# Depthwise convolution by four token phases in column groups of 32, and retention's gate projections inside the attention loop

**Trace summary.** One profiled execution on the slowest core, in us unless ns is written; L12 is line 12 of the kernel. 1 busy time (PEld: TensorE's weight loads), 2 busy tenths in 40 slices (PEclk: granted clock), 3 DMA queues, 4 the chain that ended last, 5 costly groups with the idle time before them and its releaser, 6 DMA issues.

```text
span 897.6 us, 13464 instructions; the slowest of 8 cores (887.0 to 897.6 us)
## 1 busy us (share of the span) xinstructions
PE 815.2 (91%) x4864; PEld 369.7 (41%) x4864; DVE 338.8 (38%) x537; ACT 293.4 (33%) x497; POOL 108.8 (12%) x140
## 2 busy tenths in 40 slices
PE   1169899999999799999999989999999999999995
PEld 0123444444444344444444444444444444444442
DVE  2247465545622111221145655645642121211133
ACT  4144251575721111131134225156661111111121
POOL 1010343000000010001110052300000000001100
PEclk9579999999999999999999999999999999999998
DMA  8997877694747769319989194848085735328993
GB/s 190 154 216 126 126 127 117 97 141 95 106 72 121 126 113 168 66 33 155 154 140 165 24 168 88 148 78 152 2 141 95 131 56 94 57 41 130 158 178 140
DMA packets 32509, 105.22 MB, mean 117 GB/s; under 512 B 2240, under 2 KB 2752, under 8 KB 32192
## 3 DMA queue, kind: packets, MB, share of 16 engines
q0 software_dynamic: 26688, 91.82, 62.9%
q1 hardware_dynamic: 5760, 12.55, 4.2%
HBM read 190.94 MB, written 5.24 MB: 219 GB/s over the span
## 4 chain that ended last, share of the span: by engine, by line
PE 75%; DMA 14%; DVE 4%; ACT 3%; issue 3%; SPq 0%; POOL 0%; DVEq 0%; ACTq 0%; POOLq 0%
PE ps L435 39%; PE ps L716 17%; DMA wring<-w_ada 9%; PE ps L541 5%; PE ps L683 4%; PE ps L487 3%; DMA xT_sb<-xT 3%; PE ps L424 1%; DMA wring<-w_rq 1%; PE ps L416 1%; ACT hT L767 1%; PE ps L442 1%; PE ps L563 1%; ACT sqb L754 1%; ACT L873 1%
## 5 line engine op out<-in xcount | busy, mean ns | idle before, releaser
L435 PE MATMUL ps<-hT,wring 128*128 128x512 bf16 x1984 | 444.6, 381 | 12.3 <-DMA wring<-w_rk 7.7
L435 PEld LDWEIGHTS ps<-hT,wring 128*128 128x128 bf16 x1984 | 192.7, 98 | 248.1 <-issue 22.9
L716 PE MATMUL ps<-arena,wring 128*128 128x512 bf16 x704 | 152.6, 379 | 0.0
L1228 DVE TENSOR_TENSOR arena<-ps,arena 128x512 bf16<-128x512 f32 x88 | 60.9, 692 | 229.9 <-PE ps L435 229.1
L956 ACT ACTIVATE arena<-ps 128x512 f32<-128x512 f32 x88 | 52.5, 597 | 245.3 <-PE ps L435 245.3
L716 PEld LDWEIGHTS ps<-arena,wring 128*128 128x128 bf16 x704 | 68.9, 98 | 83.1
L1218 DVE SCALAR_TENSOR_TENSOR xT_sb<-ps,mod,xT_sb 128x512 f32<-128x512 f32 x64 | 48.0, 750 | 141.3 <-PE ps L716 116.8
L754 ACT ACTIVATE sqb<-xT_sb 128x512 bf16<-128x512 f32 x80 | 47.6, 621 | 117.5 <-DVE xT_sb L1218 109.1
L541 PE MATMUL ps<-arena,wring 128*128 128x512 bf16 x248 | 59.0, 380 | 0.0
L683 PE MATMUL ps<-yTm,wring 128*128 128x512 bf16 x256 | 57.6, 379 | 0.0
L416 PE MATMUL ps<-wring,silu_c 128*32 128x128 bf16 x768 | 17.2, 239 | 44.4 <-DMA wring<-w_ada 44.3
(11 more groups left out here) (132 smaller groups left out, 526.4 us busy)
## 6 DMA issues: line engine op xcount, KB each, us to landing
wring<-w_ada POOLq DMA_DIRECT2D x24, 1024.0 KB, 14.8
wring<-w_ffi POOLq DMA_DIRECT2D x22, 1024.0 KB, 10.8
wring<-w_ffo POOLq DMA_DIRECT2D x32, 704.0 KB, 8.0
xT_sb<-xT SPq DMA_DIRECT2D x16, 256.0 KB, 11.6
wring<-w_wo POOLq DMA_DIRECT2D x4, 1024.0 KB, 13.1
yT<-xT_sb SPq DMA_DIRECT2D x16, 256.0 KB, 3.9
wring<-w_dg POOLq DMA_DIRECT2D x4, 992.0 KB, 17.9
wring<-w_rk POOLq DMA_DIRECT2D x2, 1024.0 KB, 20.5
```

Of the source, the lines that this page charges most:

```text
L435: ins = e.matmul(pst[:], lhsT=wv_kt(kt), rhs=hT[:, kt, HS[half]], start=(kt == 0), stop=(kt == 7))
L716: ins = e.matmul(pst[:], lhsT=wv[:, j, :], rhs=act[:, j, HS[half]], start=(j == 0), stop=(j == 21))
L1228: e.tensor_tensor(out=act[:, j, HS[half]], in0=big.of('Up', l, j, half)[:], in1=sgt[:, n % 2, :], op=ALU.mult).then_inc(big.by_dve.mark('U ...
```

**Starting point.**

| what | before |
|---|---|
| time, median of 3 runs | 900.53 us (898.69 to 901.21) |
| the profiled execution | 899.15 us, span 897.6 us on its slowest core |
| spans of the 8 cores | 887.0 to 897.6 us |
| TensorE busy | 815.2 us (91%), 4864 matmuls |
| VectorE busy | 338.8 us (38%) |
| ScalarE busy | 293.4 us (33%) |
| GpSimd busy | 108.8 us (12%) |
| DMA moved | 105.22 MB, mean 117 GB/s |
| chain that ended last | TensorE 75%, DMA 14%, VectorE 4%, ScalarE 3%, issue 3% |

**Task.**

```python
def _conformer_conv(a, dw, b, ln_g, ln_b, pw):
    a1, a2 = jnp.split(a, 2, axis=-1)
    h = a1 * jax.nn.sigmoid(a2)
    h = lax.conv_general_dilated(h, dw[:, None, :].astype(h.dtype), window_strides=(1,),
                                 padding=[(CONV_W // 2, CONV_W // 2)],
                                 dimension_numbers=('NWC', 'WIO', 'NWC'),
                                 feature_group_count=GROUP_W) + b
    hf = h.astype(F32)
    mu = jnp.mean(hf, axis=-1, keepdims=True)
    var = jnp.mean(jnp.square(hf - mu), axis=-1, keepdims=True)
    hn = (hf - mu) * lax.rsqrt(var + EPS) * ln_g.astype(F32) + ln_b.astype(F32)
    return jax.nn.silu(hn).astype(a.dtype) @ pw
...
    # in _retention; on is the normalized read-out of both directions
    return jax.nn.silu(g) * on, jnp.stack([s_f, s_b], axis=1)
...
    # in the main function, for each layer l
    mod_lat = (jax.nn.silu(c) @ w_ada[l] + b_ada[l])[:, None, :]
```

**Change tried.** The convolution's projections no longer give 128 channels by 512 tokens. `pe_conv_block` computes 32 channels for each of the four token phases (token = 4t + f), phase f in column group f, with hT read at a stride of four tokens. hcp then has, on its partitions, 4 phases by 32 channels, and along its free axis 8 channel blocks, 4 segments and 64 steps with a border of 4. A tap is now a 128 by 32 weight that mixes four input phases into one output phase; for the four output phases 8, 9, 9 and 8 shifts are wanted, 34 in all, for each of four channel blocks, which lie in the four column groups. `act_conv_out` puts the phases back in token order. The taps run in chunks 0 to 3 of the attention loop; in chunks 4 to 7 the loop now has the projections of retention's gate (`sg`), which stood in `pe_gated`. Three modulation rows of layer 1 (4, 5 and 6) move into the FFN of layer 0, row 6 of layer 0 moves to chunk 3 of the loop, and the others there follow. The ring's slots are 4352 wide and dealt out in another order; lnb and sqc become one buffer cb for each half, and sg lies in a part of sqb.

```diff
+FFN_MODS = FIRST_MODS + (4, 5, 6)
+LATE_MODS = ((6, 7, 8, 9), (7, 8, 9))
+
+TAP0 = (-4, -4, -4, -3)
+NTAP = (8, 9, 9, 8)
 MODS = [(l, cc) for l in range(DEPTH) for cc in FIRST_MODS + tuple(range(4, 12))]
 H1_AT = (3, 0)
 UNITS = [(s, h, half) for half in range(2) for s in range(2) for h in range(4)]
...
+        sg = sqb[:, 4:8, :].rearrange("p (t h) c -> p t (h c)", t=2)
...
-                if u in (10, 13):
+                if l == 0 and u in (10, 13):
                     pe_mod(e, l, 4 + (u - 10) // 3)
...
+        def pe_conv_block(e, l, name, q):
+
+
+            cv = wview(('conv', l))
+            pst = big.take(e, name, l, q)
+            for b in range(2):
+                c0 = (256 if name == 'a2' else 0) + (2 * q + b) * 32
+                for kt in range(8):
+                    for f in range(4):
+                        ins = e.matmul(pst[f * 32:(f + 1) * 32, b * 256:(b + 1) * 256], lhsT=cv[:, kt, c0:c0 + 32],
+                                       rhs=hT[:, kt, :].rearrange("p (t f) -> p f t", f=4)[:, f, :], start=(kt == 0), stop=(kt == 7),
+                                       tile_position=(0, f * 32), skip_group_check=True)
+            ins.then_inc(big.full.mark(name, l, q), 1)
+
         def pe_conv_proj(e, l):
-            cv = wview(('conv', l))
             e.wait_ge(*w_here(('conv', l)))
-            for half in range(2):
-                for ti in range(2):
-                    pe_project(e, lambda kt: cv[:, kt, (2 + ti) * 128:(3 + ti) * 128], l, 0, half, 'a2', l, ti, half)
-                    if half == 0 and ti == 0:
-                        pe_outer(e, l, 0)
-                        pe_outer(e, l, 1)
-                    pe_project(e, lambda kt: cv[:, kt, ti * 128:(ti + 1) * 128], l, 0, half, 'a1', l, ti, half)
-                    if half == 0:
-                        pe_outer(e, l, 2 + ti)
+            for q in range(4):
+                pe_conv_block(e, l, 'a2', q)
+                if q == 0:
+                    pe_outer(e, l, 0)
+                    pe_outer(e, l, 1)
+                pe_conv_block(e, l, 'a1', q)
+                if q < 2:
+                    pe_outer(e, l, 2 + q)
...
-        def pe_taps(e, l, c, part):
-
-            ti, half = (c // 2) % 2, c // 4
-            if c % 2 == 0 and part == 0:
-                if c < 4:
-                    e.wait_ge(*w_here(('dg', l, ti)))
-                    e.wait_ge(h_edge.sem, h_edge.at(l, ti, 1))
-                big.take(e, 'conv', l, ti, half)
-            pst = big.of('conv', l, ti, half)
+        def pe_taps(e, l, ti, f):
+
+            if f == 0:
+                e.wait_ge(*w_here(('dg', l, ti)))
+                e.wait_ge(h_edge.sem, h_edge.at(l, ti, 1))
+            if f % 2 == 0:
+                big.take(e, 'conv', l, ti, f // 2)
+            pst = big.of('conv', l, ti, f // 2)
             dg = wview(('dg', l, ti))
-            k0 = (c % 2) * 16 + part * 8
-            for k in range(k0, min(k0 + 8, 31)):
-                ins = e.matmul(pst[:].rearrange("p (s x) -> p s x", s=2), lhsT=dg[:, k, :],
-                               rhs=hcp[:, ti, 2 * half:2 * half + 2, k:k + 256], start=(k == 0), stop=(k == 30))
-            if k == 30:
-                ins.then_inc(big.full.mark('conv', l, ti, half), 1)
+            for d in range(NTAP[f]):
+                x = 4 + TAP0[f] + d
+                for b in range(4):
+                    ins = e.matmul(pst[b * 32:(b + 1) * 32, f % 2 * 256:(f % 2 + 1) * 256].rearrange("p (s t) -> p s t", s=4),
+                                   lhsT=dg[:, b, sum(NTAP[:f]) + d, :], rhs=hcp[:, 4 * ti + b, :, x:x + 64], start=(d == 0),
+                                   stop=(d == NTAP[f] - 1), tile_position=(0, b * 32), skip_group_check=True)
+            if f % 2:
+                ins.then_inc(big.full.mark('conv', l, ti, f // 2), 1)
...
             pst = solo.take(e, 'pw', l, half, to)
-            e.matmul(pst[:], lhsT=pwv[:, l, 0, to * 128:(to + 1) * 128], rhs=lnb[:, 0, :], start=True, stop=False)
-            e.matmul(pst[:], lhsT=pwv[:, l, 1, to * 128:(to + 1) * 128], rhs=lnb[:, 1, :], start=False, stop=True).then_inc(
+            e.matmul(pst[:], lhsT=pwv[:, l, 0, to * 128:(to + 1) * 128], rhs=cb[:, half, 0, :], start=True, stop=False)
+            e.matmul(pst[:], lhsT=pwv[:, l, 1, to * 128:(to + 1) * 128], rhs=cb[:, half, 1, :], start=False, stop=True).then_inc(
                 solo.full.mark('pw', l, half, to), 1)
 
+        def pe_sg(e, l, ti, half):
+            gu = wview(('gu', l))
+            if (ti, half) == (0, 0):
+                e.wait_ge(*w_here(('gu', l)))
+            pe_project(e, lambda kt: gu[:, kt, ti, :], l, 0, half, 'sg', l, ti, half)
+
         def pe_attention(e, l):
+
+            late = LATE_MODS[l]
             pe_scores(e, l, 0)
             for c in range(8):
-                pe_taps(e, l, c, 0)
-                if c == 0:
-                    pe_mod(e, l, 6)
+                if c < 4:
+                    pe_taps(e, l, c // 2, c % 2 * 2)
+                else:
+                    pe_sg(e, l, c % 2, c // 2 - 2)
+                if c == 5:
+                    pe_mod(e, l, late[1])
+                if c < 7:
+                    pe_scores(e, l, c + 1)
+                if c < 4:
+                    pe_taps(e, l, c // 2, c % 2 * 2 + 1)
+                if c == 3:
+                    pe_mod(e, l, late[0])
                 elif c == 4:
                     pe_c_mean(e, l, 0)
+                    pe_o_mean(e, l, 0, 0)
                 elif c == 5:
                     pe_o_mean(e, l, 1, 0)
+                    pe_c_var(e, l, 0)
                 elif c == 6:
                     pe_o_var(e, l, 0, 0)
-                if c < 7:
-                    pe_scores(e, l, c + 1)
-                pe_taps(e, l, c, 1)
-                if c == 2:
-                    pe_mod(e, l, 7)
-                elif c == 3:
-                    pe_mod(e, l, 8)
-                elif c == 4:
-                    pe_o_mean(e, l, 0, 0)
-                elif c == 5:
-                    pe_c_var(e, l, 0)
-                elif c == 6:
                     pe_o_var(e, l, 1, 0)
-                    pe_mod(e, l, 9)
+                elif c == 7:
+                    pe_c_mean(e, l, 1)
+                    pe_mod(e, l, late[2])
...
             pe_pm(e, l, 0, 0)
             pe_pm(e, l, 1, 0)
-            branch('sg', 0, 1)
-            pe_c_mean(e, l, 1)
-            branch('sg', 1, 1)
-            pe_o_mean(e, l, 0, 1)
             pe_gate(e, l, 0, 1)
             pe_gate(e, l, 1, 1)
-            branch('u', 0, 1)
-            pe_o_mean(e, l, 1, 1)
+            branch(0, 1)
+            pe_pw(e, l, 0, 0)
+            pe_pw(e, l, 0, 1)
             pe_pm(e, l, 0, 1)
             pe_pm(e, l, 1, 1)
-            branch('u', 1, 1)
+            branch(1, 1)
+            for cc in late[3:]:
+                pe_mod(e, l, cc)
             pe_c_var(e, l, 1)
 
         def pe_out_proj(e, l):
@@ -704,8 +734,8 @@
                 pe_project(e, lambda kt: wv[:, kt, 1, cols], l, 1, half, 'Up', l, j, half, fine=(j == 0))
                 if n == 6:
                     pe_mod(e, l, 11)
-                elif l == 0 and n in (11, 15, 19, 23):
-                    pe_mod(e, 1, FIRST_MODS[n // 4 - 2])
+                elif l == 0 and n in range(11, 39, 4):
+                    pe_mod(e, 1, FFN_MODS[n // 4 - 2])
             for half in range(2):
...
+                i = 1 + 2 * q
+                act_state(e, l, i)
+                if i < 7:
+                    act_state(e, l, i + 1)
+
+        def act_conv_out(e, l, ti, pp):
+
+            e.wait_ge(big.full.sem, big.full.at('conv', l, ti, pp))
...
         def act_sg(e, l, ti, half):
@@ -904,32 +933,30 @@
                          scale=spc('pool_scale', l * 2 + ti)).then_inc(turn.by_act.mark('pm', l, ti, half), 1)
 
         def act_attention(e, l):
-            act_conv_out(e, l, 0, 0)
-            act_conv_out(e, l, 1, 0)
+            for c in range(4):
+                act_conv_out(e, l, c // 2, c % 2)
             act_c_bf(e, l, 0)
             act_o_out(e, l, 0, 0)
             act_o_out(e, l, 1, 0)
+            act_sg(e, l, 0, 0)
             act_c_sq(e, l, 0)
             act_o_sq(e, l, 0, 0)
             act_o_sq(e, l, 1, 0)
-            act_conv_out(e, l, 0, 1)
+            act_sg(e, l, 1, 0)
+            act_c_bf(e, l, 1)
             act_roots(e, l, 0)
-            act_conv_out(e, l, 1, 1)
+            act_sg(e, l, 0, 1)
+            act_sg(e, l, 1, 1)
             act_c_silu(e, l, 0)
-            act_sg(e, l, 0, 0)
-            act_sg(e, l, 1, 0)
             act_o_out(e, l, 0, 1)
             act_o_out(e, l, 1, 1)
-            act_pw(e, l, 0, 0)
-            act_pw(e, l, 0, 1)
-            act_c_bf(e, l, 1)
-            act_pm(e, l, 0, 0)
-            act_pm(e, l, 1, 0)
-            act_sg(e, l, 0, 1)
-            act_sg(e, l, 1, 1)
             act_o_sq(e, l, 0, 1)
             act_c_sq(e, l, 1)
             act_o_sq(e, l, 1, 1)
```

(174 more changed lines are left out.)

12 lines of the change are left out of this document (4 added, 8 removed).

**Predicted.** The prediction took TensorE, mostly its 31 taps, to set the time where the change acts. From 900.5 us it took 42.5 for taps and added 2 for projections and 9 for waits: about 869 us, range 856 to 884.

**After the run.** New time over old: 1.0287, so slower.

| what | before | after |
|---|---|---|
| time, median of 4 runs each, same chip | 900.82 us | 925.89 us |
| ratio | | 1.0287 (1.0271 to 1.0304): slower |
| span, profiled, slowest core | 897.6 us | 923.4 us |
| TensorE busy | 815.2 us, 4864 matmuls | 816.1 us, 6056 matmuls |

One of the four runs after took 1054.2 us, in a slow state in which the cores of one die were granted a lower clock; the ratios and the times of the experiments leave such runs out.

What follows compares the result with a forecast made beforehand.

Steps and rivals of the forecast that it cites:

- The price of the taps: Convolution taps in the attention loop: 136 groups of four matmuls cost about 16.5 us, 42.5 us less than the old taps.
- The projections at the price of a modulation product: Convolution's projections: 256 groups of four at 115 to 130 ns, about 31 us against 29.4 us, 1 to 3 us lost.
- The forecast's other side: Convolution's projections: if four strided streams no longer overlap, they cost 118 us and the kernel ends near 957 us; slower: 0.05.
- 4 to 5 us of new waits a layer: Loop and gated branches: less TensorE work bares serial parts and needs weights sooner, some 9 us in both layers.
- bound by TensorE: Stretch where the change acts: TensorE sets the time, busy 57.4 of 60 us, VectorE only 31 us and ScalarE 25 us.
- The modulation moved to the feed-forward stage is neutral: FFN stage: taking over modulation work there was claimed to cost or gain nothing.
- Moving retention's gate projections: Attention loop: gate projections moved in from the gated branches fill part of the new waits; no separate size given.

**Why the prediction was wrong.**

The main cause of the measured outcome: the convolution's projections read hT, the layer's normalized input, at a stride of four tokens, and in that form four matmuls in column groups take 235 ns instead of 127 ns. They cost 60.3 us instead of 28.7 us. With the stride alone taken out they cost 32.6 us, and the kernel came down from 1.0287 to 1.0053 of the time before, some 21 us; with the old projections put back it came down to 0.9955.

The sum was 900.5 us, less 42.5 us for the taps, plus 2 us for the projections, plus 9 us of new waits: 869 us. Term by term:

- The price of the taps was right. 544 matmuls in 16.5 us were forecast; a block of 36 takes 1.11 us, which is 16.8 us for 544. The 18.8 us of busy time on one core also have the tail of each block.
- The projections at the price of a modulation product, "about 31 us, so 1 to 3 us are lost", is the step that failed and that decided the direction. The price was read from a product whose moving rows lie in runs of 32 neighbouring elements and given to one that reads every fourth token. In both layers together the stage grew by 31.5 us. The forecast's other side named this mechanism in its full form (no overlap, 957 us). It came in part: four together take about twice their time and not four times.
- "4 to 5 us of new waits a layer" is the second step that failed; it cost more of the gain than it was given. Taps less waits were to leave 33.5 us of gain; loops and gated branches gave 11.7 us. TensorE's idle time there grew by 22 us in both layers (mean of the 8 cores) and not by 9 us, and its busy time fell by 34 us and not by 42.5 us. The forecast took the stretch as bound by TensorE because it was busy 94 to 100% of it. Cutting the old kernel's taps to 9 of 31, with nothing else changed, gave some 8 us for about 42 us of work. So the busy share was high because the taps filled waits that were there already: weights, masks, means, roots.
- The slower clock was not in the sum at all. With the old kernel's taps cut to 9 of 31, idle time in the loops grew, the granted clock fell from 1.00 to 0.80 and 0.83, and TensorE's busy time fell by 12.7 and 14.1 us a layer for 21 us of taps. With retention's gate projections back out of the changed kernel's loop, the clock in it was 0.75 and the loop was no shorter. In the forecast idle time costs only itself; here it also slows what follows. The Trainium skill, "TensorE: Matmul & The Clock Gate", section "What's actually happening", says that recent activity sets the gate to one of two rates. By that rule, the trace agrees: eight matmuls took 3.34 us after idle time and 1.83 us later.
- Stops for instructions, 7.5 us a core in the two loops, were not in the sum. They stand in the taps of the changed kernel and of the one with the old projections; they vanish from the taps when the shifts are cut to three, and the old taps never had one. All those of the changed kernel that are longer than 0.7 us stand at the same four places of TensorE's list on the cores and ended 1.1 to 1.7 us after an instruction block had landed. The instruction queue moved 0.84 MB in 51 blocks instead of 0.69 MB in 42. The Trainium skill, "Runtime: NRT & Kernel Launch", section "Instruction fetch mechanics", has each engine's instructions refilled in blocks of 16 KiB by a DMA queue, at a cost "mostly hidden". The blocks of the trace agree with the size; the cost was not hidden here, at one matmul every 31 ns.
- "The modulation moved to the feed-forward stage is neutral" was wrong by about 5 us. The FFN's first matrix of layer 0 took 6.0 us more with three more modulation products in it: 1.6 us of matmuls and 4.4 us more of waiting for modulation weights (mean of the 8 cores). The heads of layer 1 gave back 1.3 us.
- Moving retention's gate projections was right to count as filler: taken back, it costs 22 us.

Measured terms together: 900.8 + 31.5 - 11.7 + 6.0 - 1.3 = 925.3 us; the kernel took 925.89 us.

What stays open: how much of the loop's 37 us each of its serial waits and the slower clock would give back alone, and whether the FFN's longer waits for weights come from the three more chunks or from the new order of slots. No run here changed these by themselves.

**What to carry to other kernels.**

A busy share near 100% doesn't make an engine the bound: if its work fills waits in a chain, cutting the work bares the waits, and the clock falls as well. Before such a cut is built, thin the work in the old kernel (here 9 of 31 taps, an edit of a few lines). It warned that in the old order waits and the lower clock take back all but some 8 of 42 us. It is no ceiling: the changed kernel, with another order and other filler, got 11.7 us out of the same stretches. When a matmul is packed into column groups, price the read as well as the array: if phases have to be taken from a token axis, four bf16 streams at a stride of two ran at full speed and at a stride of four at about half. And count the instructions: at 31 ns each TensorE had to wait for them.

**What was not expected of the hardware.**

- Four column groups of 32, 256 columns each: 127 ns for the four side by side, 128 ns at a stride of 4 bytes, 235 ns at 8 bytes. A single stream at such a stride was not measured. The Trainium skill, "SBUF — State Buffer", section "Door 1: The DMA port swizzle", speaks of lines of 16 bytes and full bandwidth from two hits in a line on. A stride of 8 bytes has two hits in a line and would be free by that; for these four streams it is not, and the measurement decides.
- Long streams of matmuls at about 31 ns each stopped for up to 4 us at a time until 0.8 to 1.9 us after the next block of instructions had landed; at 59 ns each they ran 31 us a layer without one stop.
- ScalarE's copy of the convolution from PSUM took 1.18 to 1.27 us with its fp32 output spread at a stride of four elements, against 0.67 to 0.69 us before. No run changed that output alone.
